# A two-layer decoder on one core: VectorE's and ScalarE's layer loops written out, the last layer's unused halves left out, and five moves of work

## The chip, the core and the metric

The kernel runs on one core of one Trainium2 chip. The core has a matrix engine (TensorE, PE in the rows; its weight loads are PEld), three engines for elementwise work (VectorE or DVE, ScalarE or ACT, GpSimd or POOL) and a queue engine that issues transfers (SyncE or SP). Each runs its own program; they wait for one another by semaphores. The metric is the device time of one execution in microseconds (us), as the median of several runs.

## The reference

The input is a sequence of 256 tokens with 1024 features, in float32. Each of the two layers computes this (batch, heads and shapes shortened):

```python
for l in range(DEPTH):                                  # DEPTH = 2
    sh1, sc1, gt1, sh2, sc2, gt2 = split(silu(c) @ w_ada[l] + b_ada[l], 6)
    h = rms_norm(x, norm1_g[l]) * (1 + sc1) + sh1
    z = h @ w_in[l]                                     # attention, conv, rwkv, gates
    y_att  = diff_attention(z_att) @ w_att_o[l]         # two softmax maps per head
    y_conv = conformer_conv(z_conv)                     # causal convolution, 31 taps
    y_rwkv = rwkv7_time_mix(z_rwkv)                     # delta rule: state update per token
    merged = sum(sigmoid(g) * y for g, y in branches)
    x = x + (1 + gt1) * (merged @ w_out[l])
    h = rms_norm(x, norm2_g[l]) * (1 + sc2) + sh2
    x = x + (1 + gt2) * peer_ffn(h)                     # top-16 of 16384 experts, 8 heads
return rms_norm(x, final_g)
```

## The kernel before

**Staging.** All weights come as one stream of blocks of 1 MB. SyncE loads block n of a layer into slot n % 4 of a ring and waits, before each load, until the block that lay in that slot has been used. A layer is: the blocks of the input projection (names Z to Z_GATE, function `project_split`), attention with some gate products between its steps, the output products of attention and convolution, three late gate products (LATE_GATE to LATE_GATE + 2, `project`, L669), the delta-rule mixer, the output products, and then the expert layer, which goes over all 128 x 128 experts: 64 blocks of u (L1178) and 64 of v (L1199).

**Halves.** Many products are made of three passes in a fast matmul format: a number is split into a rounded part (hi) and the remainder (lo), and hi x hi, lo x hi and hi x lo are added in PSUM. ScalarE makes hi (a copy, `block_hi`, `part_hi`), VectorE makes lo (a subtraction, `block_lo`, `part_lo`). The same holds for the normalised input: `shift_hi` and `shift_lo` write zh_hi and zh_lo, and `shift` writes hT, the same values as plain float32. After the last layer hT is the output.

**Order.** There is no scheduler: each engine's program is written by hand, in the order in which it runs, and waits on semaphores. Before the change the layers are a hardware loop (`Fori`) on every engine: one program for a layer, run twice, with a branch back.

**The places that the change touches.**

- Last attention blocks: eight blocks u = 0 to 7. TensorE transposes two maps (L824), ScalarE copies them (L1334), TensorE multiplies them with v (L839), ScalarE squares and copies the result (L1340, L1341). Behind block 6 ScalarE copies the hi of two gate blocks (`part_hi`, L1271), with the load of the Sqrt table between them (`root_table`). TensorE's products with these (`split_block`, L747) lie behind the transposes of block 7.
- Bonus sums: eight matmuls of `rkk` (L925) into PSUM banks 4 to 7, which wait for ScalarE's copies of what lay there before (L1395, semaphore pre_copied) and for VectorE's product (bonus_prod). VectorE multiplies the sums by v (L2037). Behind L925 stand the projection LATE_GATE + 2 (L669), the transposes to token rows (L940) and ScalarE's copies of those; VectorE then centres the rows (L2047, L2048).
- First expansions: the mixer solves small triangular systems, of four heads at a time over two halves of the tokens, in groups g = 0 to 3 of eight matrices. For each matrix `mask_pairs` (VectorE, L2007) masks a product out of PSUM, and an expansion spreads a small inverse, loaded into `small_inverse` from DRAM, into XY. For g = 0 VectorE does the expansions (L2054), four behind each four masks; for g = 1 to 3 GpSimd does (`expand`, L2383). GpSimd's `level_part` (L2394) masks the same matrices for the first step of the solve. TensorE's `z1` (L986, four matrices at a time) waits for both. Behind the masks VectorE runs `substitute`, the small inverses of the second half.
- Turn of the layers: the accumulator of the expert layer is copied (L1609, L1611 on ScalarE, L2357 on VectorE), transposed, added to x, and the norm of the next layer is taken: squares, sums, root, `modulate` (L1630), then `shift_hi` (L1248), `block_lo` of block 0 (L1645), `shift_lo` (L1638) and `shift` (L1252). `block_hi` of block 0 stands behind the root. All engines tell GpSimd that they have left the layer (`layer_past`), which clears the semaphores and lets them go on (`layer_next`).
- End of the program: the same lines run behind the last layer; SyncE sends hT out in two transfers.

## Time and profile before

| what | value |
|---|---|
| median of 3 runs (lowest, highest) | 2755.24 us (2753.5, 2755.48) |
| the profiled execution, and its span | 2758.55 us, 2756.8 us |
| busy share of the span | PE 97%, DVE 84%, ACT 47%, POOL 20% |
| chain that ended last | PE 79%, DVE 16%, ACT 2%, DMA 2%, issue 1% |
| transfers | 593.81 MB, 215 GB/s on average |
| instructions | 51,079 |

Busy shares are averages over stages with different limits; a matmul's end is modelled, so a busy PE is not PE at its peak. The chain is followed back from the last instruction, at each step to what released it. Idle time of an engine off the chain costs nothing.

### The profile page before, as it was taken

To read this page: it belongs to the slowest core of one execution; us is meant where nothing else is said; L and a number is where in the kernel's file an instruction comes from. 1 tells how busy PE (TensorE), PEld (TensorE's weight loads), DVE (VectorE), ACT (ScalarE), POOL (GpSimd) and SP (SyncE) were. 2 spreads that over 40 slices of the span, in tenths; PEclk is the share of its full clock that TensorE was granted. 3 is DMA by queue.
4 is the path that set the end of the run, shared out by engine and by line. 5 is a ranking of instruction groups with operands and counts; after the bars stand their busy time and mean duration, and the time that the engine had idled before them with its cause. 6 is when DMAs were issued, how large, how long until landed. Compare 5 with 4: busy or idle time off the path is not lost.

```text
span 2756.8 us, 51079 instructions
## 1 busy us (share of the span) xinstructions
PE 2667.1 (97%) x19538; PEld 2429.1 (88%) x19538; DVE 2317.5 (84%) x4150; ACT 1303.6 (47%) x2150; POOL 561.9 (20%) x354
## 2 busy tenths in 40 slices
PE   6999998999999999999999999999999999999998
PEld 6998887899999997787899988788999999877776
DVE  7998887779988768888879998868899887788887
ACT  4543522444567863333355344224455777433334
POOL 0000002120876740000000000030228676100000
PEclk9999999999999999999999999999999999999998
DMA  7553460556888788878745535435468887878885
GB/s 294 190 188 123 151 222 11 189 218 215 219 247 265 216 262 290 282 272 290 244 150 185 183 115 199 138 108 185 184 225 237 250 251 211 287 279 282 289 285 187
DMA packets 258987, 593.81 MB, mean 215 GB/s; under 512 B 82608, under 2 KB 198064, under 8 KB 200240
## 3 DMA queue, kind: packets, MB, share of 16 engines
q1 hardware_dynamic: 192656, 572.74, 59.4%
q0 software_dynamic: 36864, 0.15, 2.7%
q10 hardware_dynamic: 29216, 17.57, 2.2%
q8 instruction: 158, 2.59, 0.4%
q14 instruction: 93, 0.76, 0.1%
HBM read 537.27 MB, written 53.08 MB: 214 GB/s over the span
## 4 chain that ended last, share of the span: by engine, by line
PE 79%; DVE 16%; ACT 2%; DMA 2%; issue 1%; POOL 0%; DVEq 0%; SPq 0%; POOLq 0%; ACTq 0%
PE ps L1199 26%; PE ps L1178 20%; PE ps L707 13%; PE ps L669 6%; DVE u_lo L2174 2%; PE ps L795 2%; DMA ring<-in_stream 1%; PE ps L747 1%; PE ps L1187 1%; DVE region L1754 1%; PE ps L957 1%; DVE region L2225 1%; DVE region L2234 1%; DVE region L2228 1%; DVE region L2235 1%
## 5 line engine op out<-in xcount | busy, mean ns | idle before, releaser
L1178 PE MATMUL ps<-h_hi,u_hi 128*128 128x256 f32 x2048 | 574.6, 281 | 3.3 <-DVE u_lo L2174 3.0
L1178 PE MATMUL ps<-h_hi,u_lo 128*128 128x256 f32 x2048 | 572.5, 280 | 0.0
L1178 PE MATMUL ps<-h_lo,u_hi 128*128 128x256 f32 x2048 | 571.3, 279 | 0.0
L2426 POOL DMA_INDIRECT gate_rows<-route x256 | 470.7, 1839 | 280.2 <-DVE route L2288 124.7
L2174 DVE TENSOR_TENSOR u_lo<-ring,u_hi 128x1024 fp32r<-128x1024 f32 x256 | 312.5, 1221 | 107.4 <-ACT u_hi L1541 104.1
L1178 PEld LDWEIGHTS ps<-h_hi,u_hi 128*128 128x128 f32 x2048 | 383.5, 187 | 7.0 <-DVE u_lo L2174 6.7
L1178 PEld LDWEIGHTS ps<-h_lo,u_hi 128*128 128x128 f32 x2048 | 384.9, 188 | 0.0
L1178 PEld LDWEIGHTS ps<-h_hi,u_lo 128*128 128x128 f32 x2048 | 384.3, 188 | 0.0
L1562 ACT ACTIVATE u_hi<-ring 128x1024 fp32r<-128x1024 f32 x192 | 204.0, 1063 | 324.1 <-PE ps L1199 324.1
L2181 DVE TENSOR_TENSOR u_lo<-ring,u_hi 128x1024 fp32r<-128x1024 f32 x192 | 234.8, 1224 | 51.0 <-ACT u_hi L1562 50.8
L1541 ACT ACTIVATE u_hi<-ring 128x1024 fp32r<-128x1024 f32 x256 | 269.2, 1052 | 0.0
L1199 PE MATMUL ps<-u_hi,w_hi 128*128 128x512 f32 x768 | 242.7, 397 | 0.5 <-DVE w_lo L2318 0.5
L1199 PE MATMUL ps<-u_hi,w_lo 128*128 128x512 f32 x768 | 241.4, 395 | 0.0
L1199 PE MATMUL ps<-u_lo,w_hi 128*128 128x512 f32 x768 | 241.3, 395 | 0.0
L1569 ACT ACTIVATE region<-ps 128x256 f32<-128x256 f32 x256 | 97.0, 379 | 253.2 <-PE ps L1178 246.8
L1754 DVE SCALAR_TENSOR_TENSOR region<-region,prm 128x256 f32<-128x256 f32 x480 | 201.9, 480 | 2.2
L1199 PEld LDWEIGHTS ps<-u_hi,w_hi 128*128 128x128 f32 x768 | 143.1, 188 | 40.1 <-issue 6.7
L1199 PEld LDWEIGHTS ps<-u_hi,w_lo 128*128 128x128 f32 x768 | 144.3, 188 | 34.9
L1199 PEld LDWEIGHTS ps<-u_lo,w_hi 128*128 128x128 f32 x768 | 144.3, 188 | 34.8
L2394 POOL TENSOR_TENSOR ring<-region,cst 128x512 f32<-128x512 f32 x8 | 9.0, 1134 | 777.0 <-DVE region L2007 774.5
L1645 DVE TENSOR_TENSOR zw_lo<-ring,zw_hi 128x2048 fp32r<-128x2048 f32 x67 | 153.1, 2288 | 17.0 <-ACT zw_hi L1266 16.5
L1266 ACT ACTIVATE zw_hi<-ring 128x2048 fp32r<-128x2048 f32 x67 | 128.3, 1918 | 67.4 <-PE ps L707 48.5
(407 smaller groups left out, 5370.9 us busy)
## 6 DMA issues: line engine op xcount, KB each, us to landing
ring<-in_stream SPq DMA_DIRECT2D x456, 1024.0 KB, 7.7
act_rows<-region SPq DMA_DIRECT2D x256, 128.0 KB, 2.0
gate_rows<-rstd ACTq DMA_DIRECT2D x2, 8192.0 KB, 29.7
region<-gate_rows SPq DMA_DIRECT2D x256, 64.0 KB, 3.9
region<-act_rows SPq DMA_DIRECT2D x128, 128.0 KB, 4.3
small_inverse<-act_rows SPq DMA_DIRECT2D x128, 128.0 KB, 4.2
gate_rows<-route POOLq DMA_INDIRECT x256
region<-in_c SPq DMA_DIRECT2D x7, 512.0 KB, 5.6
```

Source lines behind the costliest of these rows:

```text
L669: ins = mm(o[:, a, :], w[:, k, a * P:(a + 1) * P], src[:, k, :], start=k == 0, stop=k == KD - 1)
L707: ins = mm(o[:, a, :], x, y, start=k == 0 and i == 0, stop=k == KD - 1 and i == 2)
L1178: ins = mm(ps[:, c % 4, 0:T], x, y[:, k, :], start=k == 0 and i == 0, stop=k == KD - 1 and i == 2)
L1199: ins = mm(ps[:, 4 + 2 * tt + half, :], x, y[c % V_DEEP][:, half * 512:(half + 1) * 512], start=c == 0 and i == 0, stop=c == CHUNKS - 1 an ...
L1266: A(zw_hi[(n - Z) % 3][:, :, :], blk[n % SLOTS], ACT.Copy).then_inc(S["zw_hi"], 1)
L1541: A(u_hi[:, c % U_DEEP, :], ring[:, n % SLOTS, (c % 2) * D:(c % 2 + 1) * D], ACT.Copy).then_inc(S["u_hi"], 1)
L1562: A(v_hi[c % V_DEEP], ring[:, n % SLOTS, (c % 2) * D:(c % 2 + 1) * D], ACT.Copy).then_inc(S["v_hi"], 1)
L1645: vec.tensor_tensor(zw_lo[:, n % SLOTS], blk[n % SLOTS], zw_hi[(n - Z) % 3][:, :, :].bitcast(F32), ALU.subtract)\
L1754: ins = vec.scalar_tensor_tensor(cy[:, k, :], upad[:, k, tap:tap + T], V("conv_w", tap * KD + k), cy[:, k, :], ALU.mult, ALU.add)
L2174: vec.tensor_tensor(u_lo[:, c % U_DEEP, :], ring[:, slot, (c % 2) * D:(c % 2 + 1) * D], u_hi[:, c % U_DEEP, :].bitcast(F32), ALU.subtract) ...
L2181: vec.tensor_tensor(v_lo[c % V_DEEP], ring[:, slot, (c % 2) * D:(c % 2 + 1) * D], v_hi[c % V_DEEP].bitcast(F32), ALU.subtract).then_inc(S[ ...
L2426: gp.indirect_dma_start(gate_cells, bass.IndirectOffsetOnAxis(ap=gate_at[:, r:r + 1].bitcast(I32), axis=0), gate_weight[:, r:r + 1], None, ...
```

## The change

ScalarE's and VectorE's loops over the layers become Python loops, so that both layers stand in their programs one behind the other (881 and 1465 rows before, 1739 and 2862 after); TensorE, GpSimd and SyncE keep their hardware loops. Behind the last layer `block_hi`, `shift_hi`, `block_lo` and `shift_lo` are left out, since nothing reads what they write, and `shift` waits for `modulate` by itself. Behind the first layer `block_hi(Z)` and `block_lo(Z)` stand ahead of `layer_past`, and so ahead of the accumulator's copies. The bonus sums are put between the two halves of the projection LATE_GATE + 2. The second gate block's hi of the attention stage is copied behind L1334 of block 7, and the Sqrt table is loaded behind all blocks. The expansions of group 0 go from VectorE to GpSimd.

```diff
@@ TensorE
                 pre_pairs(2, 3)
-                pe.wait_ge(S["pre_copied"], 8)
-                pe.wait_ge(S["bonus_prod"], 1)
-                for k in range(KD):
-                    ins = mm(ps[:, 4 + k // 2, k % 2 * T:(k % 2 + 1) * T], head_ones, rkk[:, k, :], start=True, stop=True)
-                ins.then_inc(S["bonus_mm"], 1)
-                project(LATE_GATE + 2, hT)
+                def bonus_sums():
+                    pe.wait_ge(S["pre_copied"], 8)
+                    pe.wait_ge(S["bonus_prod"], 1)
+                    for k in range(KD):
+                        ins = mm(ps[:, 4 + k // 2, k % 2 * T:(k % 2 + 1) * T], head_ones, rkk[:, k, :], start=True, stop=True)
+                    ins.then_inc(S["bonus_mm"], 1)
+                project(LATE_GATE + 2, hT, amid=bonus_sums)
@@ ScalarE
-            def shift():
+            def shift(turn):
                 for k in range(KD):
+                    act.wait_ge(S["h_scaled"], k + 1)
                     A(hT[:, k, :], sqx[:, k, :], ACT.Identity, bias=ada[:, k:k + 1]).then_inc(S["h_ready"], 1)
...
-            with act.Fori(0, DEPTH) as l:
+            for l in range(DEPTH):
...
                     if u + 2 < 8:
                         att_exp(u + 2)
+                    if u == 7:
+                        part_hi(MIX_O - 1, gw_hi[1])
                     act.wait_ge(S["att_out"], u + 1)
...
                         part_hi(MIX_O - 2, gw_hi[0])
-                        root_table()
-                        part_hi(MIX_O - 1, gw_hi[1])
+                root_table()
                 act.wait_ge(S["att_sums"], 1)
...
                 act.wait_ge(S["early_cleared"], 1)
+                if l < DEPTH - 1:
+                    block_hi(Z)
                 layer_past(act)
...
                 norm_root(0)
-                block_hi(Z)
-                shift_hi(0)
-                shift()
+                if l < DEPTH - 1:
+                    shift_hi(0)
+                shift(0)
                 layer_next(act, l)
@@ VectorE
-            with dve.Fori(0, DEPTH) as l:
+            for l in range(DEPTH):
...
-                for half in range(2):
-                    mask_pairs(0, *range(half * 4, half * 4 + 4))
-                    if half == 0:
-                        dve.wait_ge(small_in, 16 * (P // SUB))
-                    for j in range(4):
-                        ins = vec.tensor_tensor(*expansion(0, half * 4 + j), ALU.mult)
-                    ins.then_inc(S["expanded"], 1)
+                mask_pairs(0, *range(GRP))
...
                 next_gains(prm_in)
+                if l < DEPTH - 1:
+                    block_lo(Z)
                 layer_past(dve)
...
                 rows_recip(0)
-                first_norm()
+                if l < DEPTH - 1:
+                    first_norm(False)
+                else:
+                    modulate(0)
                 layer_next(dve, l)
@@ GpSimd
                 def expand(g, half):
-                    pool.wait_ge(S["z1_mm"], ((g - 1) * LEVELS + 2) * 2 + half + 1)
-                    pool.wait_ge(S["dxy_added"], (g - 1) * DXY + 4 + 2 * half + 2)
+                    if g:
+                        pool.wait_ge(S["z1_mm"], ((g - 1) * LEVELS + 2) * 2 + half + 1)
+                        pool.wait_ge(S["dxy_added"], (g - 1) * DXY + 4 + 2 * half + 2)
                     pool.wait_ge(small_in, 16 * (P // SUB) * (g // 2 + 1))
...
                 pool.wait_ge(used, taken(LATE_GATE + 2))
+                expand(0, 0)
+                expand(0, 1)
                 for g in range(4):
```

`first_norm(block)` is `modulate(0)`, then `block_lo(Z)` if block is true, then `shift_lo(0)`.

The order of instructions at three places, before and after. The lines are those of each kernel (after, a line is 3 to 11 higher); x8 means eight such instructions in a row.

TensorE ahead of the delta-rule mixer, before: late gate products (L669 from hT), pair products (L913), bonus sums (L925), transposes (L940), pairs (L957).

```order
L669 MATMUL ps<-hT,ring 128x256 x16
L913 MATMUL ps<-region 128x128 x16
L669 MATMUL ps<-hT,ring 128x256 x16
L913 MATMUL ps<-region 128x128 x16
L925 MATMUL ps<-region,cst 128x256 x8
L669 MATMUL ps<-hT,ring 128x256 x16
L940 MATMUL ps<-cst,region 128x128 x32
```

The same engine and place after:

```order
L669 MATMUL ps<-hT,ring 128x256 x16
L913 MATMUL ps<-region 128x128 x16
L669 MATMUL ps<-hT,ring 128x256 x8
L928 MATMUL ps<-region,cst 128x256 x8
L669 MATMUL ps<-hT,ring 128x256 x8
L944 MATMUL ps<-cst,region 128x128 x32
```

The bonus sums (L925, now L928) moved half a projection back.

VectorE at the start of the mixer, before: centring (L2047, L2048), masks (L2007), expansions (L2054), then the substitution (from L1986).

```order
L2047 TENSOR_REDUCE small<-region 128x16
L2048 SCALAR_TENSOR_TENSOR region<-small,region 128x1024
L2007 TENSOR_TENSOR region<-ps,cst 128x512 x4
L2054 TENSOR_TENSOR region<-small_inverse,cst 128x2x64 x4
L2007 TENSOR_TENSOR region<-ps,cst 128x512 x4
L2054 TENSOR_TENSOR region<-small_inverse,cst 128x2x64 x4
L1986 MEMSET route 128x256
```

The same engine and place after:

```order
L2056 TENSOR_REDUCE small<-region 128x16
L2057 SCALAR_TENSOR_TENSOR region<-small,region 128x1024
L2016 TENSOR_TENSOR region<-ps,cst 128x512 x8
L1995 MEMSET route 128x256
L1997 MEMSET route 128x16
```

GpSimd in the same place after (before, the row of L2392 with x8 that comes first here was not there):

```order
L2392 TENSOR_TENSOR region<-small_inverse,cst 128x2x64 x8
L2403 TENSOR_TENSOR ring<-region,cst 128x512 x4
L2392 TENSOR_TENSOR region<-small_inverse,cst 128x2x64 x8
L2403 TENSOR_TENSOR hT<-region,cst 128x512
L2403 TENSOR_TENSOR hT<-hot,cst 128x512
```

The eight expansions of group 0 left VectorE and stand ahead of GpSimd's first masks.

ScalarE behind attention block 6, before: hi copies of two gate blocks (L1271), copy of the maps of block 7 (L1334), its results (L1340, L1341).

```order
L1271 ACTIVATE gw_hi_58<-ring 128x2048
L1238 ACT_TABLE_LOAD
L1238 ACTIVATE spare<-cst 128x1
L1271 ACTIVATE gw_hi_59<-ring 128x2048
L1334 ACTIVATE region<-ps 128x512
L1340 ACTIVATE region<-ps 128x2x128
L1341 ACTIVATE region<-ps 128x2x128
L1354 ACTIVATE small<-ps,cst 128x16
```

The same engine and place after:

```order
L1276 ACTIVATE gw_hi_58<-ring 128x2048
L1339 ACTIVATE region<-ps 128x512
L1276 ACTIVATE gw_hi_59<-ring 128x2048
L1347 ACTIVATE region<-ps 128x2x128
L1348 ACTIVATE region<-ps 128x2x128
L1242 ACT_TABLE_LOAD
L1242 ACTIVATE spare<-cst 128x1
L1360 ACTIVATE small<-ps,cst 128x16
```

The copy of the maps moved ahead of the second hi copy, and the table load behind the results.

## Rows read from the trace of the kernel before

**Rows 1.** Timeline, last attention block: start us, us, engine, line, operation [idle before <-releaser]

```profile
289.24 1.28 ACT L1238 ACT_TABLE_LOAD   x1
...
289.37 3.15 PE L747 MATMUL ps<-zh_hi,gw_hi 128*128 128x256 f32 x16
...
290.64 1.90 ACT L1271 ACTIVATE gw_hi<-ring 128x2048 fp32r<-128x2048 f32 x1
...
292.45 0.58 ACT L1334 ACTIVATE region<-ps 128x512 f32<-128x512 f32 x1
...
293.08 1.16 PE L839 MATMUL ps<-region 128*128 128x128 f32 x8 [0.56 <-ACT region L1334]
```

**Rows 2.** Timeline, bonus sums

```profile
402.29 3.72 PE L925 MATMUL ps<-region,cst 128*128 128x256 f32 x16 [1.25 <-ACT region L1395]
...
405.85 7.07 PE L669 MATMUL ps<-hT,ring 128*128 128x256 f32 x32
...
408.25 2.28 DVE L2037 TENSOR_TENSOR region<-ps,region 128x2048 f32<-128x2048 f32 x1
```

**Rows 3.** Timeline, first masks, expansions and solve step

```profile
419.42 2.48 DVE L2007 TENSOR_TENSOR region<-ps,cst 128x512 f32<-128x512 f32 x4
420.76 3.27 PE L957 MATMUL ps<-region 64*128 64x256 f32 x16 [2.42 <-DVE region L2007]
...
422.06 1.20 POOL L2394 TENSOR_TENSOR ring<-region,cst 128x512 f32<-128x512 f32 x1 [384.43 <-DVE region L2007]
...
425.91 2.70 DVE L2054 TENSOR_TENSOR region<-small_inverse,cst 128x128 f32<-128x128 f32 x4
...
426.27 0.68 PE L986 MATMUL ps<-region,ring 64*64 64x64 f32 x16
...
428.76 0.68 PE L986 MATMUL ps<-region,ring 64*64 64x64 f32 x16 [1.81 <-DVE region L2054]
```

**Rows 4.** One line's instructions, L2054 in layer 0: duration ns min/median/max

```profile
L2054 DVE TENSOR_TENSOR region<-small_inverse,cst x8: 278/286/1201, 421.8 to 428.3; 128x128 f32<-128x128 f32 x8
```

**Rows 5.** Timeline, GpSimd's expansions of group 1 and VectorE's masks beside them

```profile
442.26 3.02 POOL L2383 TENSOR_TENSOR region<-small_inverse,cst 128x128 f32<-128x128 f32 x8 [11.63 <-PE ps L984]
...
443.30 1.29 DVE L2007 TENSOR_TENSOR hot<-ps,cst 128x512 f32<-128x512 f32 x2
```

**Rows 6.** One line's instructions, ScalarE's loads of the small inverses, 415 to 420

```profile
L499 ACTq DMA_DIRECT2D small_inverse<-small_inverses x4: 309/506/508, 416.5 to 417.9; - x4
...
DMA to landing us min/median/max: 1.9/2.4/2.5
```

**Rows 7.** Turn of the layers: load of block 0, timeline, TensorE's loop branch (ns)

```profile
L635 SPq DMA_DIRECT2D ring<-in_stream x1: 343/343/343, 1367.9 to 1367.9; - x1
...
DMA to landing us min/median/max: 4.7/4.7/4.7
...
1380.78 1.03 ACT L1609 ACTIVATE region<-ps 128x1024 f32<-128x1024 f32 x1 [8.68 <-PE ps L1199]
...
1382.17 0.69 DVE L2357 COPY region<-ps 128x512 f32<-128x512 f32 x1 [4.56 <-PE ps L1199]
...
1391.41 3.30 ACT L1248 ACTIVATE zh_hi<-region,ada 128x256 fp32r<-128x256 f32 x8 [0.23 <-DVE region L1630]
...
1397.82 3.70 ACT L1266 ACTIVATE zw_hi<-ring 128x2048 fp32r<-128x2048 f32 x2
...
L770 PEldq COMPARE_BRANCH  x1: 3359/3359/3359, 1390.0 to 1390.0; - x1
```

**Rows 8.** Timeline, end of the program

```profile
2747.20 3.30 ACT L1248 ACTIVATE zh_hi<-region,ada 128x256 fp32r<-128x256 f32 x8 [0.23 <-DVE region L1630]
...
2750.40 3.29 ACT L1252 ACTIVATE hT<-region,ada 128x256 f32<-128x256 f32 x8
```

**Rows 9.** Instruction queues of the page: packets, MB, share of 16 engines

```profile
q8 instruction: 158, 2.59, 0.4%
q14 instruction: 93, 0.76, 0.1%
```

9 lines of the change are left out of this document (5 added, 4 removed).

## The prediction, made before the changed kernel was run

> **What bounds the kernel now.** I read the chain that ended last first: most of it is TensorE, a smaller part VectorE (the shares stand in the table above). So an edit counts only where TensorE stands still, or where VectorE, ScalarE or a transfer takes over from it. The timeline then shows what happens at the five places that the diff touches: the last attention block [rows 1], the bonus sums [rows 2], the first expansions [rows 3], the turn from layer 0 to layer 1 [rows 7] and the end of the program [rows 8]. The first three occur once per layer, two times in all, and look alike in both; the rows are those of layer 0. The bracket in a row is the thing to read: the idle time of that engine just before, and who ended it. TensorE has three such gaps at edited places: 0.56 us before L839, 1.25 us before L925 and 1.81 us before the second L986.
>
> The sum is made against the profiled execution: 2758.55 us, with a span of 2756.8 us in it. It lies 3.3 us over the median of the runs, 2755.24 us. All savings lie inside the span, so I subtract them from the median.
>
> **Last attention block (ScalarE).** Before, ScalarE puts the second weight copy (290.64, 1.90 us) ahead of L1334, the copy of the transposed maps, which therefore starts at 292.45 [rows 1]. The transposes it reads are TensorE's work ahead of L747, so they are there at 289.4. After, L1334 comes first and would run from about 289.4 to 290.0. L839 then follows TensorE's own work: the 16 matmuls of L747 that began at 289.37 end 0.56 us before L839 starts. So 0.56 us go and no more, since TensorE is busy up to there. The weight copy starts at 290.0, earlier than before, and the Sqrt table load (1.28 us) moves to where ScalarE waits for the sums of the heads; if that cover were gone it would cost 1.28 us. Bounds 0 to 0.56; I take 0.56, the gap itself.
>
> **Bonus sums (TensorE).** Before, L925 waits 1.25 us for ScalarE's copies, with the whole projection L669 behind it [rows 2]. From 402.29 to 412.92 TensorE then works without a gap, 10.63 us. After, the first half of the projection (half of 7.07 us) starts where the gap began, at 402.29 - 1.25 = 401.04, and covers the copies, which are there at 402.29. The same 10.63 us end at 411.67: gain 1.25 us. What is late next: VectorE's L2037 reads the bonus sums. They would be there at 401.04 + 3.5 + 3.6 = 408.1, and up to 408.3 if the pieces overlap less; L2037 began at 408.25 [rows 2], so it slips by 0.1 us at most. It is 2.28 us long and ends at 410.6, a us before TensorE's transposes need it at 411.67. ScalarE's gate and copies and VectorE's centring behind it hang on the end of the projection and move along. Bounds 1.0 to 1.25; I take 1.25.
>
> **First expansions (VectorE to GpSimd).** Before, VectorE does four masks (L2007), four expansions (L2054), four masks, four expansions, and TensorE's second half of L986 waits 1.81 us for the last [rows 3]. An expansion takes 0.28 us by itself, but up to 1.20 us [rows 4]; the last four took 2.70 us instead of 1.1. After, GpSimd does all eight ahead of its first L2394. Eight of its own expansions take 3.02 us [rows 5]. They start when the small inverses are in: ScalarE issues the last load at 417.9, and it lands within 2.5 us [rows 6], at 420.4. On the old clock that gives 423.4 for the eight and, with 1.20 us more, 424.6 for the first L2394; TensorE wants it at 426.27. Slack 1.7 us. The second L2394 needs the eighth mask. Without expansions between them the masks would end at 419.42 + 2 x 2.48 = 424.4, but the last two need TensorE's L957, which ends at 424.03; so 425.3, and 426.5 with the second L2394. TensorE reaches the second half at 426.95. It no longer waits: 1.81 us gone, and not more, since it is busy from 420.76 on. The masks don't suffer beside GpSimd: two of them took 1.29 us while expansions ran there [rows 5], half of four in 2.48 us [rows 3]. Bounds 0 (GpSimd late) to 1.81; I take 1.81.
>
> The rows show a shared resource: VectorE's expansions, with both inputs in SBUF, stretch from 0.28 to 1.20 us beside L2394, and masks from PSUM don't. The Trainium skill, "SBUF — State Buffer", section "Who interferes with whom", says that a VectorE instruction with two SBUF inputs contends with a GpSimd instruction that reads SBUF, and that the loser blocks fully. The trace agrees, and the rule speaks against this edit in one point: VectorE's substitution, next after the masks, now stands beside three L2394. From the rows that is three blocks of 0.9 us, 2.8 us; but it starts at 425.3 instead of 428.6, 3.3 us earlier, so it ends no later than before. By the rule and without it the sum is the same.
>
> **Turn of the layers.** ScalarE's copy of block 0 (1.9 us) and VectorE's remainder of it move ahead of the accumulator's copies, into time that was idle: 8.68 us before L1609, 4.56 us before L2357. The load that they wait for is issued at 1367.9 and lands 4.7 us later [rows 7], so the copy would end near 1374.5, six us before L1609 starts. Nothing is late behind it. What does it bring? ScalarE's L1248 waited for VectorE's modulation, not for the copy [rows 7], and TensorE could start its first product only after its own loop branch, 3.36 us from 1390.0 on, and that loop stays. So 0.
>
> **Loops written out.** ScalarE's first copy of the next layer follows its previous instruction without idle time (no bracket at 1397.82) [rows 7]: its branch was hidden. VectorE then waits for ScalarE. Gain 0.
>
> **End of the program.** In the last layer eight L1248 (3.30 us) stand ahead of the eight L1252 that write the output [rows 8]. After, L1252 runs at the place and pace of L1248, behind the modulation: the last one ends at 2747.20 + 3.30 = 2750.50 instead of 2750.40 + 3.29 = 2753.69, and both output transfers move with it. Gain 3.2 us.
>
> **Sum.** 3.2 + 2 x (0.56 + 1.25 + 1.81) = 3.2 + 7.24 = 10.4 us. 2755.24 - 10.4 = 2744.8 us; the profiled execution would be 2748.1 us.
>
> **Rivals.**
>
> 1. GpSimd late. Its eight expansions end later than reckoned and take VectorE's place as the last wait of L986. For: its first L2394 is queued behind a load and 3 us of work. Against: 1.7 us of slack. If the 1.81 us stay, 3.2 + 2 x 1.81 = 6.8 us: 2748.4 us. Chance 0.10.
>
> 2. The middle gains are swallowed. Each layer has later stretches of VectorE and of block loads on the chain; if those keep their own time, only the end counts: 2755.24 - 3.2 = 2752.0 us. Against: the loads are issued when TensorE frees a slot, and VectorE's pieces wait for TensorE's products, so both move with it. Chance 0.08.
>
> 3. The branches were not hidden. The rows show 3.36 us for TensorE's branch and nothing for ScalarE's. If a branch like TensorE's did delay the first blocks of layer 1, 3.36 us more would go: 2741.4 us. Chance 0.06. The Trainium skill, "Runtime: NRT & Kernel Launch", section "Instruction fetch mechanics", says that a taken branch breaks the sequential prefetch, and that kernels prefer full unrolling for that; TensorE's row agrees, ScalarE's shows no cost.
>
> 4. Slower: the written-out programs run dry. VectorE's and ScalarE's programs are twice as long, and where a fetch comes late on the chain it may cost what TensorE's branch cost, 3.36 us. Three such stalls use up 10.1 of the 10.4 us; a fifth, 16.8 us in all, makes the kernel slower by over 0.2%: 2761.6 us. Against: the instruction queues moved 2.59 + 0.76 MB [rows 9] for 51,079 instructions executed, 66 bytes for each, so the second pass of the loop was fetched as well; straight code is nothing new. Chance 0.05.
>
> **Numbers.** The forecast, 2744.8 us, has 0.71. Low end: the full sum and rival 3, 13.8 us, give 2741.4, so 2741. High end: the end and the bonus sums at their lower bound, 3.2 + 2 x 1.0 = 5.2 us, give 2750.0, and the runs shown spread over 2 us, so 2751. Outside lie rivals 2 and 4 and a little more. A measurement of this kernel can tell about 0.2%, 5.5 us, from no change. Faster: 0.71 + 0.10 + 0.06, less 0.02 for a forecast that falls short, 0.85. Same: rival 2 and that 0.02, 0.10. Slower: rival 4, 0.05.
>
> **What would show it.** In the trace of after: no idle time ahead of the counterparts of L839, L925 and the second L986; VectorE's eight masks in one run of some 6 us with a short break in it; GpSimd's eight expansions, 3 us, done by about the sixth mask; the eight L1252 of the end right behind the modulation; the first product of layer 1 behind a branch as before. It would be wrong if a new wait for GpSimd stands at L986, if L2037 waits for the bonus sums for more than 0.1 us, or if ScalarE or VectorE show idle time that "issue" ended.

## The result, and the profile after

The changed kernel takes 2738.26 us (median of 4 runs, 2735.44 to 2741.26), the kernel before 2755.36 us in the same comparison: a ratio of 0.9936, with a 95% interval of 0.9922 to 0.9950. In a second comparison, beside some of the experiments below, the ratio was 0.9950 (0.9937 to 0.9964). So the change saves about 14 to 18 us. The forecast was 10.4 us, and both medians, 2738.3 and 2740.9 us, lie below the low end of the range, 2741.0 us. The direction and the places were right; the sum was too small by a quarter to two fifths.

The two profiled executions differ by even more: their spans are 2756.8 and 2736.8 us. One pair of executions is not the effect, though. Runs of one and the same kernel spread over some 12 us here (the kernel before: 2750.45 to 2762.39 us in 27 runs), and much of that spread goes with how long TensorE runs at the lower of its two clock levels: its mean granted clock, as a share of full speed, is 0.991 in the fastest of these runs and 0.987 in the slowest.

**The places that were forecast.** First the timeline of the changed kernel at the last attention block, which answers to [rows 1] (start us, us, engine, line, operation, and in brackets the idle time before and who ended it):

```profile
288.12 0.66 PE L824 MATMUL ps<-cst,region 128*128 128x128 f32 x4 [0.69 <-DVE region L1848]
288.94 0.61 ACT L1339 ACTIVATE region<-ps 128x512 f32<-128x512 f32 x1
289.21 2.12 PE L747 MATMUL ps<-zh_hi,gw_hi 128*128 128x256 f32 x16 [0.43 <-ACT gw_hi L1276]
289.42 1.94 ACT L1276 ACTIVATE gw_hi<-ring 128x2048 fp32r<-128x2048 f32 x1
291.17 1.05 PE L839 MATMUL ps<-region 128*128 128x128 f32 x8
...
292.94 1.28 ACT L1242 ACT_TABLE_LOAD   x1
```

The copy of the maps (L1339, L1334 before) runs first, at 288.94, the weight copy behind it, the table load behind the last copies. L839 has no bracket any more. L747 ahead of it waits 0.43 us for the first weight copy; the edit did not bring that wait, which is 1.27 us long where the edit is undone (below). But look at the duration of L747: the same sixteen products take 2.12 us, and 3.15 us in [rows 1]. That is not a wait, and nothing in the diff touches it.

The next rows are the timeline at the bonus sums and the first solve step, which answer to [rows 2] and [rows 3]:

```profile
398.01 3.72 PE L669 MATMUL ps<-hT,ring 128*128 128x256 f32 x16
401.57 3.62 PE L928 MATMUL ps<-region,cst 128*128 128x256 f32 x16
405.02 3.62 PE L669 MATMUL ps<-hT,ring 128*128 128x256 f32 x16
...
405.38 2.28 DVE L2046 TENSOR_TENSOR region<-ps,region 128x2048 f32<-128x2048 f32 x1
...
416.17 2.95 POOL L2392 TENSOR_TENSOR region<-small_inverse,cst 128x128 f32<-128x128 f32 x8 [378.72 <-DMA small_inverse<-small_inverses]
416.47 3.27 PE L961 MATMUL ps<-region 64*128 64x256 f32 x16 [2.41 <-DVE region L2016]
...
419.68 2.60 PE L1070 MATMUL ps<-hT,ring 128*128 128x256 f32 x8
...
419.77 1.29 DVE L2016 TENSOR_TENSOR region<-ps,cst 128x512 f32<-128x512 f32 x2 [0.85 <-PE ps L961]
421.14 1.09 POOL L2403 TENSOR_TENSOR ring<-region,cst 128x512 f32<-128x512 f32 x1 [0.98 <-DVE region L2016]
...
422.21 1.15 PE L990 MATMUL ps<-region,ring 64*64 64x64 f32 x32
```

The bonus sums (L928) stand between the halves of the projection without a bracket. GpSimd's eight expansions take 2.95 us (3.02 were taken from [rows 5]) and end at 419.12, when VectorE's sixth mask (418.93) is just done. L990 is one row of 32 products now, with no wait in the middle, where [rows 3] had two rows with 1.81 us between. That is layer 0, where L961 took 3.27 us. In layer 1 of the same trace L961 took 2.33 us, and there the second half of L990 does wait, for GpSimd:

```profile
1771.44 0.68 PE L990 MATMUL ps<-region,ring 64*64 64x64 f32 x16
1772.49 0.68 PE L990 MATMUL ps<-region,ring 64*64 64x64 f32 x16 [0.37 <-POOL ring L2403]
```

The turn of the layers and the end of the program, same view ([rows 7], [rows 8]), and TensorE's loop branch (duration in ns, lowest, median, highest):

```profile
1384.32 3.75 PE L684 MATMUL ps<-zh_hi,zw_hi 128*128 128x256 f32 x16 [2.91 <-ACT zh_hi L1252]
...
2729.88 3.22 DVE L1638 SCALAR_TENSOR_TENSOR region<-xT,gs,ps 128x256 f32<-128x256 f32 x8 [1.31 <-PE ps L762]
2730.40 3.30 ACT L1257 ACTIVATE hT<-region,ada 128x256 f32<-128x256 f32 x8 [2.03 <-DVE region L1638]
```

```profile
L770 PEldq COMPARE_BRANCH  x2: 83/1801/3519, 1380.5 to 2729.0; - x2
```

The eight L1257 that write the output run right behind the modulation. The first product of layer 1 (L684, 1384.32) still starts when the branch of 3.52 us that began at 1380.5 has ended. Its bracket names ScalarE's L1252, but the first of the eight L1252 started at 1381.96 already.

**What was not forecast.** The view of stretches gives, for each stretch, the length, the busy time of five engines (with the number of instructions) and then PEclk, TensorE's mean granted clock, where 1.00 is the level of 2.4 GHz and 0.5 that of 1.2 GHz. The kernel before, at the attention block, at the projection L669 behind the kk sums, and ahead of the first solve step:

```profile
286.00:294.00 8.00, 6.00 (x36) 5.19 (x34) 6.80 (x13) 6.71 (x8) 0.00 (x0) 0.79 0.55 197
...
355.00:363.00 8.00, 8.00 (x38) 7.01 (x38) 7.93 (x11) 2.84 (x3) 0.00 (x0) 0.79 0.90 356
...
421.00:425.00 4.00, 4.00 (x19) 2.64 (x18) 4.00 (x9) 0.73 (x2) 1.20 (x1) 0.57 0.00 0
```

The same places in the changed kernel:

```profile
286.00:294.00 8.00, 6.14 (x50) 5.76 (x50) 6.80 (x13) 6.96 (x9) 0.00 (x0) 1.00 0.52 197
...
353.00:361.00 8.00, 8.00 (x46) 7.26 (x46) 7.93 (x11) 2.86 (x3) 0.00 (x0) 1.00 0.88 348
...
416.00:422.00 6.00, 5.47 (x24) 3.79 (x24) 5.03 (x11) 1.44 (x4) 4.85 (x10) 0.72 0.00 0
```

Two stretches at 1.2 GHz are gone, one is still there. In the granted clock of the whole trace the kernel before has 51.2 us of such stretches ahead of the last norm (two of 10.2 us, at the turn of the layers and behind the expert layer's norm in layer 0, and nine of 3.4 us), the changed kernel 41.0 us. Ahead of them TensorE waited, or it ran products of one or two columns (the sums of squares L756, the kk sums L890).

To see the effect free of the spread I cut each trace at the same instructions of TensorE. For layer 0 of the changed kernel the cuts are these three rows of the timeline:

```profile
288.12 0.66 PE L824 MATMUL ps<-cst,region 128*128 128x128 f32 x4 [0.69 <-DVE region L1848]
...
386.94 2.06 PE L913 MATMUL ps<-region 64*128 64x128 f32 x32
...
563.57 1.84 PE L756 MATMUL ps<-cst,region 128*128 128x1 f32 x16
```

Segment A runs from the transposes of block 7 (L824) to the first L913, here 98.8 us, and holds the attention edit. Segment B runs from there to the first sums of squares of the expert layer's norm, here 176.6 us, and holds the bonus sums and the expansions. With the experiments there are 19 traces of two layers each. The table leaves out those in whose segment a filler or another edit stands.

| segment, edits in it | layers | mean us (lowest, highest) |
|---|---|---|
| A, attention as before | 12 | 102.2 (101.6, 103.4) |
| A, attention edit | 24 | 100.4 (98.1, 103.0) |
| B, neither edit | 6 | 180.1 (179.5, 181.0) |
| B, bonus sums alone | 4 | 180.2 (179.9, 180.6) |
| B, expansions alone | 4 | 177.9 (177.5, 178.1) |
| B, both | 14 | 176.1 (175.2, 177.2) |

Per layer that is 1.9 us for the attention edit (forecast 0.56) and 4.0 us for the two others together (forecast 1.25 + 1.81 = 3.06). From the last transposes to the end of the program it is 18.5 us without and 14.8 us with the edit of the end, in the mean of 7 and 11 traces: 3.7 us (forecast 3.2). From the accumulator's transposes of layer 0 to segment A of layer 1 it is 264.0 us in the mean of 7 traces with the old turn and 263.9 us in the mean of 10 with the new one: the turn gave 0, as forecast. The sum, 2 x (1.9 + 4.0) + 3.7 = 15.5 us, is what the two comparisons show. The rest of the 20.0 us between the two profiles is spread: from the norm to the second query product the profiled run of before took 24.1 us in layer 0, with 13.7 us at 1.2 GHz; layers with 3.4 us of it take 20.2 to 20.4 us.

The means mix layers in which TensorE ran at different clock levels, and sorted by that they say more. From the first L913 to the first product behind the solve step (L1006, in the changed kernel L1010) the kernel before takes 42.46 us in layer 0 and 42.47 us in layer 1. Of the 14 layers with both edits, the 7 that have a stretch at 1.2 GHz ahead of the solve step, as the kernel before has in both layers, take 39.2 to 39.4 us: 3.0 to 3.3 us less, where 3.06 was forecast. The 7 that have none there take 38.0 to 38.4 us, 4.0 to 4.5 us less. It is alike in segment A. In layers with one stretch at the transposes of block 7 and one some 68 us later it takes 101.6 us with the old order (4 layers) and 100.9 to 101.0 us with the new one (8 layers): 0.6 to 0.7 us less, where 0.56 was forecast. With the later stretch alone it takes 101.6 to 102.4 us (6 layers) and 99.8 us (2 layers). So the forecast holds where TensorE is as slow as in the rows it was read from, and what it lacked came in the other layers.

### The profile page after: what moved, and what is told of

Its sections match the earlier page's. It is cut to its first block, busy times and chain, and to the rows that moved or that the text cites. A ratio compares the mean times of both kernels' runs of the same rounds, so it can differ in the third digit from the quotient of the medians.

```text
span 2736.8 us, 51045 instructions
## 1 busy us (share of the span) xinstructions
PE 2657.6 (97%) x19538; PEld 2421.2 (88%) x19538; DVE 2306.6 (84%) x4125; ACT 1299.0 (47%) x2141; POOL 579.7 (21%) x370
## 4 chain that ended last, share of the span: by engine, by line
PE 67%; DVE 15%; POOL 9%; DMA 4%; issue 3%; ACT 2%; SPq 0%; ACTq 0%; DVEq 0%; POOLq 0%
PE ps L1203 25%; PE ps L707 13%; PE ps L1182 11%; POOL gate_rows L2437 9%; PE ps L669 4%; PE ps L795 2%; DMA ring<-in_stream 2%; PE ps L747 2%; DMA gate_rows<-route 2%; DVE u_lo L2177 1%; PE ps L961 1%; DVE region L1763 1%; DVE region L1726 1%; PE ps L1025 1%; PE ps L1012 1%
## 5 line engine op out<-in xcount | busy, mean ns | idle before, releaser
L2437 POOL DMA_INDIRECT gate_rows<-route x256 | 483.2, 1887 | 277.1 <-DVE route L2291 124.7
L2392 POOL TENSOR_TENSOR region<-small_inverse,cst 128x128 f32<-128x128 f32 x64 | 23.9, 405 | 829.7 <-DMA small_inverse<-small_inverses 760.1
L1271 ACT ACTIVATE zw_hi<-ring 128x2048 fp32r<-128x2048 f32 x66 | 126.4, 1918 | 68.1 <-PE ps L707 48.8
```

What stands on the lines that cost most here:

```text
L1271: A(zw_hi[(n - Z) % 3][:, :, :], blk[n % SLOTS], ACT.Copy).then_inc(S["zw_hi"], 1)
L2437: gp.indirect_dma_start(gate_cells, bass.IndirectOffsetOnAxis(ap=gate_at[:, r:r + 1].bitcast(I32), axis=0), gate_weight[:, r:r + 1], None, ...
```

## The experiments

Each kernel was timed against the kernel before; gains are the ratio times the median of before. The theories: (1) the gain is the idle time that the profile of before shows at the edited places; (2) it is more, since TensorE's clock level goes with what TensorE did before, and a stretch at 1.2 GHz that lies ahead of a wait is hidden by it; (3) the written-out programs or less crowding of VectorE save time elsewhere.

**Loops written out, nothing else.**

```diff
-            with act.Fori(0, DEPTH) as l:
+            for l in range(DEPTH):
...
-            with dve.Fori(0, DEPTH) as l:
+            for l in range(DEPTH):
```

> The kernel before with only VectorE's and ScalarE's loops written out; no work moves. Theory 1 (the time came from waits of TensorE that went, and from TensorE's clock around them): no difference to before, 0 +- 1.5 us, and TensorE's stretches at 1.2 GHz stand about where they stood (288, 356, 421, 571 to 592, 1387 us). Theory 2 (the written-out programs themselves save the 6.7 us that the sum lacks, by branches and fetches that were not hidden): 5 to 7 us faster than before.

Ratio 1.0000 (0.9992 to 1.0009), 12 runs. ScalarE's rows at the turn of the layers (timeline) follow one another without a bracket, as in [rows 7]:

```profile
1391.46 3.29 ACT L1252 ACTIVATE hT<-region,ada 128x256 f32<-128x256 f32 x8
1394.66 3.71 ACT L1266 ACTIVATE zw_hi<-ring 128x2048 fp32r<-128x2048 f32 x2
```

Theory 3 falls for the programs. The profile is instructive in another way: its span is 2751.8 us, 5.0 us less than that of the kernel before, with the same work in the same order. It has 37.5 us of stretches at 1.2 GHz where that had 51.2.

**Parts taken out of the changed kernel.** First the attention edit, by putting the copy and the table load back behind block 6:

```diff
-                    if u == 7:
-                        part_hi(MIX_O - 1, gw_hi[1])
...
                         part_hi(MIX_O - 2, gw_hi[0])
-                root_table()
+                        root_table()
+                        part_hi(MIX_O - 1, gw_hi[1])
```

> The changed kernel with the second weight copy and the Sqrt table load of the attention stage back behind block 6. Theory 1, gap alone: the wait ahead of L839 is back in both layers, 2 x 0.56 = 1.1 us, so 16.0 us faster than before instead of 17.1. Theory 1 with the clock: in layer 0 TensorE's lead changed by 1.9 us at this place, because the 16 products ahead of L839 ran at 2.4 GHz in 2.12 us; with the copy back at 292.45 us they wait for it whatever their clock, so 1.9 + 0.4 = 2.3 us go, and up to 1.6 us more where the projection behind (L669) falls to 1.2 GHz again: 13.2 to 14.8 us faster than before.

Ratio 0.9962 (0.9949 to 0.9975): 10.5 us faster than before, less than either theory forecast, with an interval of 6.9 to 14.1 us. Segment A is back at 102.4 us in both layers. The timeline of TensorE at this place:

```profile
289.80 2.06 PE L747 MATMUL ps<-zh_hi,gw_hi 128*128 128x256 f32 x16 [1.27 <-ACT gw_hi L1276]
...
293.50 1.16 PE L839 MATMUL ps<-region 128*128 128x128 f32 x8 [1.65 <-ACT region L1339]
```

L747 runs at 2.4 GHz here, 2.06 us, and the wait for ScalarE is 1.65 us where [rows 1] show 0.56. The two differences, 1.09 us each, are the same: ScalarE sets the time of L839, and a slow L747 only hides a part of the wait.

Then the expansions, back on VectorE:

```diff
-                mask_pairs(0, *range(GRP))
+                for half in range(2):
+                    mask_pairs(0, *range(half * 4, half * 4 + 4))
+                    if half == 0:
+                        dve.wait_ge(small_in, 16 * (P // SUB))
+                    for j in range(4):
+                        ins = vec.tensor_tensor(*expansion(0, half * 4 + j), ALU.mult)
+                    ins.then_inc(S["expanded"], 1)
...
-                expand(0, 0)
-                expand(0, 1)
```

> The changed kernel with the first eight expansions back on VectorE. By the gap alone 2 x 1.81 = 3.6 us are lost: 13.5 us faster than before. With TensorE's clock as a second cause the wait also shifts the stretches at 1.2 GHz, by up to one of them (3.4 us long, at most 1.7 us of loss) per layer in either direction: 10 to 17 us faster. Theory 3 (VectorE is relieved beyond that place, so that the expert layer's first half gains its 1.1 us per layer): the gain in the stretch 750 to 790 us goes as well, 11.3 us faster, and the lead over before no longer grows there.

Ratio 0.9960 (0.9947 to 0.9974): 11.0 us faster than before, 2.8 to 6.6 us less than the changed kernel's two results, which does not tell the theories apart. Segment B does: at 180.3 and 180.6 us it is 4.2 and 4.5 us over the mean with both edits, so the expansions are worth more here than their wait of 1.81 us per layer. TensorE's timeline tells why (second L961, L990 in two halves, the gate product behind):

```profile
416.48 2.33 PE L961 MATMUL ps<-region 64*128 64x256 f32 x16 [2.42 <-DVE region L2016]
...
424.48 0.68 PE L990 MATMUL ps<-region,ring 64*64 64x64 f32 x16 [3.13 <-DVE region L2063]
```

The wait is 3.13 us, not 1.81. In [rows 3] the second half started at 428.76 and the second L957 at 420.76: 8.00 us. Here it is 424.48 - 416.48, 8.00 us again. VectorE sets this time, and the wait is what TensorE's own work leaves of it. In the kernel before L957 ran at 1.2 GHz, 3.27 us, and here at 2.4 GHz, 2.33 us; L1066 took 2.37 there and L1070 1.99 here. So 1.3 us of the price of the expansions stood in TensorE's slowness. Theory 3 falls for VectorE as well: from the first u products of the expert layer to the accumulator's transposes it is 741.1 us in the mean of the 14 layers with these expansions on VectorE and 741.2 us in the 24 with them on GpSimd.

The copies of block 0, back behind the norm (`block_hi` and `block_lo` moved back):

> The changed kernel with the copy and the remainder of block 0 back behind the norm at the turn of the layers. The prediction's step: nothing waits for them, so no difference to the changed kernel, 17.1 us faster than before. Rival: at the turn the changed kernel lost 1.76 us, since TensorE stayed at 1.2 GHz for 13.7 instead of 10.2 us; if the moved copies are the cause of that, 1.8 us come back here: 18.9 us faster. If instead VectorE's remainder of block 0 delays the first products of layer 1, 1 to 2 us are lost: 15 to 16 us faster.

Ratio 0.9944 (0.9930 to 0.9957), 15.4 us faster than before, within the changed kernel's own two results. The moved copies bring nothing that can be measured. The stretch at the turn was 13.7 us long here too, so they are not its cause.

The bonus sums, back ahead of the projection:

```diff
-                project(LATE_GATE + 2, hT, amid=bonus_sums)
+                bonus_sums()
+                project(LATE_GATE + 2, hT)
```

> The changed kernel with the bonus sums back ahead of the projection. By the gap alone 2 x 1.25 = 2.5 us are lost: 11 to 14 us faster than before. Coupled waits: the stretch at 421 us is back behind this wait and no longer hidden by a wait for the expansions, 1.25 + 1.7 us per layer, up to 5.9 us lost: 8 to 11 us faster than before.

Ratio 0.9951 (0.9937 to 0.9964), 13.5 us faster than before: the time agrees with the gap alone and lies outside the 8 to 11 us of the coupled waits, but its interval, 9.9 to 17.4 us, reaches into both, so it cannot tell the theories apart. Segment B can: 177.5 and 178.0 us, 1.7 us over the mean with both edits, and a stretch at 1.2 GHz lies ahead of the solve step in both layers.

**Parts put into the kernel before, alone and together.** The edits are those of the diff.

> The kernel before with the attention stage's part of the change alone (second weight copy behind L1334 of block 7, Sqrt table behind all blocks). By the gap of the profile before: 2 x 0.56 = 1.1 us faster. By the gap with TensorE's clock: the last L839 came 4.8 us behind the transposes of block 7 with TensorE at 1.2 GHz and 5.6 us with it at 2.4 GHz, so ScalarE set that end and the gap was small only because TensorE was slow; without ScalarE's copy L839 comes 3.0 us (2.4 GHz) to 4.0 us (1.2 GHz) behind them, 0.8 to 2.6 us per layer; the L898 products come 73.5 us behind the transposes where no stretch at 1.2 GHz lies between, 75 to 78.4 where one or two do, 77.1 to 77.9 in the kernels with the old order: 2 to 6 us faster in all.

> The kernel before with the move of the first eight expansions from VectorE to GpSimd alone. By the gap of the profile before: 2 x 1.81 = 3.6 us faster. By the gap with TensorE's clock: with the expansions on VectorE the second half of the z1 products (L986) stands 8.00 us behind the second L957 run whether TensorE ran at 1.2 GHz there (wait 1.81 us) or at 2.4 GHz (wait 3.13 us), so VectorE sets it; without them TensorE needs 6.3 us (1.2 GHz) or 4.8 us (2.4 GHz): 1.7 to 3.2 us per layer, 3.4 to 6.4 us in all.

> The kernel before with the bonus sums amid the projection alone. Additive theory (each edit gives its own gap): 2 x 1.25 = 2.5 us faster. Theory of the coupled waits (a wait that is closed only takes its own time away if the next wait does not grow, and TensorE's stretches at 1.2 GHz move from a place where a wait hides them to one where they count): closing this wait also removes the stretch at 421 us that lay ahead of the wait for VectorE's expansions, that wait grows from 1.81 to about 3.1 us, and a stretch may follow it (as in the run with the expansions undone, at 425 us): 0 +- 1.5 us.

> The kernel before with the bonus sums amid the projection and the first expansions on GpSimd, nothing else. Additive theory: the bonus sums 2.5 us, the expansions 3.8 us as measured alone: 6.3 us faster than before. Coupled waits: without the wait for the expansions the missing stretch at 421 us is worth up to 1.7 us in each layer, on top: 8 to 10 us faster than before.

> The kernel before with the attention move, the bonus sums amid the projection and the expansions on GpSimd; the loops, the turn of the layers and the end of the program as before. Additive theory: 2.0 + 0.8 + 3.8 = 6.6 us by the single runs, 7.2 us by the gaps of the profile before. Coupled waits: what the changed kernel has (13.8 to 17.1) less the end (3.2 to 4.2 us): 10 to 13.5 us faster than before.

Gains: attention alone 1.9 us (ratio 0.9993, 0.9984 to 1.0002), expansions alone 3.9 us (0.9986, 0.9977 to 0.9995), bonus sums alone 0.8 us (0.9997, 0.9988 to 1.0006). Bonus sums and expansions together 6.9 us (0.9975, 0.9966 to 0.9984), where the parts add up to 4.7 us; all three 10.7 us (0.9961, 0.9947 to 0.9974), where they add up to 6.6 us. The intervals are too wide to show by themselves that the sum is more than its parts. Segment B shows it: the bonus sums give -0.1 us alone and 1.8 us once the expansions are moved; the expansions give 2.2 us alone and 4.1 us once the bonus sums are moved.

How a wait of 1.25 us can be closed for nothing is seen in TensorE's timeline with the bonus sums alone:

```profile
419.41 2.33 PE L961 MATMUL ps<-region 64*128 64x256 f32 x16 [2.42 <-DVE region L2011]
421.67 1.99 PE L1070 MATMUL ps<-hT,ring 128*128 128x256 f32 x8
423.59 0.68 PE L990 MATMUL ps<-region,ring 64*64 64x64 f32 x16
427.41 0.68 PE L990 MATMUL ps<-region,ring 64*64 64x64 f32 x16 [3.13 <-DVE region L2058]
428.02 1.41 PE L961 MATMUL ps<-region 64*128 64x256 f32 x8
429.36 3.36 PE L1070 MATMUL ps<-hT,ring 128*128 128x256 f32 x8
```

Counted from the first L913 the second half of L990 comes at 37.54 us instead of 38.86: 1.32 us earlier, as forecast. L961 and L1070 ahead of it run at 2.4 GHz. But the wait is 3.13 us now, and behind it L1070 takes 3.36 us instead of 1.99: the stretch at 1.2 GHz has moved from ahead of the wait, where the wait hid it, to behind it. The first product after that (L1010) comes at 42.78 us, where it came at 42.46 us before. The 1.3 us are given back at once, in both layers.

With the expansions alone there is no wait to hide the stretch ahead of L986:

```profile
422.95 3.27 PE L957 MATMUL ps<-region 64*128 64x256 f32 x16 [2.41 <-DVE region L2007]
426.15 2.48 PE L1066 MATMUL ps<-hT,ring 128*128 128x256 f32 x8
428.56 1.15 PE L986 MATMUL ps<-region,ring 64*64 64x64 f32 x32
```

L957 and L1066 are slow, and L986 waits for nothing but them. With both edits, here in the run without the attention edit, the same three rows are short:

```profile
419.85 2.33 PE L961 MATMUL ps<-region 64*128 64x256 f32 x16 [2.42 <-DVE region L2015]
422.11 1.99 PE L1070 MATMUL ps<-hT,ring 128*128 128x256 f32 x8
424.04 1.37 PE L990 MATMUL ps<-region,ring 64*64 64x64 f32 x32
```

From the second L957 (or L961) to L986 (or L990) it is 4.2 us here and 5.6 us above. With both edits the stretch is missing in 7 of 14 layers, and there up to the whole 1.32 + 3.13 = 4.45 us are gained: the first L1010 comes at 38.0 us (38.4 in one layer) instead of 42.46.

**Is the clock the cause, or only there beside it?** Products whose result nobody reads, put into a wait, change nothing but what TensorE does. First with the expansions back on VectorE, in the wait of 3.13 us (`range(12)`, then `range(6)`):

```diff
+                        if g == 0 and lev == 0 and half == 1:
+                            for k in range(12):
+                                mm(ps[:, 6, 0:T], ident, hT[:, k % KD, :], start=True, stop=True)
```

> The changed kernel with the first expansions back on VectorE, as in the run before, but with twelve products of 128x256 (12 x 0.226 = 2.7 us, their result is not read) in TensorE's wait of 3.13 us for them. The work on the path is the same. If TensorE's clock follows what it did before, the stretch at 1.2 GHz that came behind this wait (425 us, 3.4 us long, 1.7 us of loss per layer) goes or moves, and the z1 and dxy products behind it (L1010) come 4.6 instead of 5.2 us behind the second z1 half: about 1 to 1.7 us per layer in the trace, 2 to 3.4 us faster than the run with the expansions undone, 12 to 13.5 us faster than before. If the clock does not follow it: no difference to that run, 10 us faster than before.

I had sized this wrongly. Such a product is two instructions of 0.227 us, so twelve take 5.45 us and push the second half of the solve step back by 2.2 us in layer 0 and by 3.8 us in layer 1, where a stretch ahead of the first half adds 1.6 us. The kernel is only 1.4 us faster than before (0.9995, 0.9986 to 1.0004), 9.6 us less than without the filler, far more of a loss than the 0.5 and 2.2 us by which the first L1010 is still late. One thing can be read from it all the same: the stretch behind the wait is missing in both layers, and by the first L1010 1.6 us of the delay are caught up in each. With six products:

> The changed kernel with the first expansions back on VectorE and six products of 128x256 (0.454 us each, 2.7 us; their result is not read) in TensorE's wait of 3.13 us for them. If TensorE's clock follows what TensorE did before: the stretch at 1.2 GHz behind this wait (425 and 1784 us, 1.64 us of loss, which the too long filler already removed in both layers) stays away, and nothing else is late: 3.3 us faster than the run with the expansions undone, 13 us faster than before. If the clock does not follow it, or a stretch comes behind the next wait in its place: as that run, 10 us faster than before.

```profile
422.42 0.68 PE L993 MATMUL ps<-region,ring 64*64 64x64 f32 x16
423.03 2.86 PE L981 MATMUL ps<-hT,cst 128*128 128x256 f32 x12
426.24 0.68 PE L993 MATMUL ps<-region,ring 64*64 64x64 f32 x16 [0.35 <-DVE region L2066]
426.85 1.13 PE L961 MATMUL ps<-region 64*128 64x256 f32 x8
427.92 1.99 PE L1073 MATMUL ps<-hT,ring 128*128 128x256 f32 x8
```

Locally theory 2 holds: the gate product behind the wait takes 1.99 us, where it took 2.96 us in the run without filler, and segment B is 178.6 us in both layers instead of 180.3 and 180.6. The first L1010 comes 41.14 and 41.15 us behind the first L913, not 42.78 us: with the stretch kept away, the 1.32 us of the bonus sums are no longer given back. But the kernel was expected to be 13 us faster than before, and is 6.3 us faster (0.9977, 0.9966 to 0.9987), no better than without filler. In this trace the norm behind segment B has 10.2 us at 1.2 GHz in each layer, 3.4 us in the run without filler, and takes 23.1 us instead of 20.4. The run with twelve products had 13.7 us there in layer 0, and 24.7 us. So a stretch that is kept away at one place may come back at the next. Whether the fillers cause that, one trace of each cannot say; it stays open, and with it why these two kernels are slower than the one without filler.

The same in the changed kernel, in its waits of 2.41 us (five products) and 1.84 us (four):

> The changed kernel with five products of 128x256 (2.27 us) in TensorE's wait of 2.41 us for the third mask and four (1.82 us) in its wait of 1.84 us for GpSimd's mask of group 1; their result is not read. If the stretches at 1.2 GHz that follow these waits (417 and 445 us, 1793 us in layer 1) stay away and TensorE is what sets the end there: 1.7 us for each, 3 to 5 us faster than the changed kernel, 17 to 21 us faster than before by the pooled runs. If VectorE or GpSimd set the end there, or the stretch moves to the next wait: no difference to the changed kernel, 14 to 17 us faster than before.

Ratio 0.9940 (0.9927 to 0.9954), 16.5 us: no difference to the changed kernel in time. Segment B has no stretch at all any more and takes 174.8 and 174.9 us, 1.3 us under the mean with both edits. Segment A had two stretches in each layer and took 100.9 us. Two other tries at a better kernel: one used real work, the first quarter of the last gate product, in the wait of 2.41 us:

```diff
                 for s in range(0, GRP, 2):
+                    if s == 4:
+                        pe.wait_ge(S["tok_T_copied"], 8)
+                        last_gate(0)
                     pairs(0, s)
-                pe.wait_ge(S["tok_T_copied"], 8)
-                last_gate(0)
```

> The changed kernel with the first quarter of the last gate product (L1070, 1.99 us of TensorE at 2.4 GHz) moved into TensorE's wait of 2.41 us for VectorE's third mask, where nothing ran. By the gap alone VectorE's eighth mask (421.06) and GpSimd's part behind it (422.23) set the second half of z1, which began at 422.8: 0.5 us per layer, 1 us in all. If the wait is also what TensorE's stretch at 1.2 GHz (417.5 us, 3.4 us long) follows, that stretch goes, the masks 7 and 8 no longer wait 0.85 us for TensorE, and 1 to 1.5 us per layer are gained: 19 to 20 us faster than before instead of 17.

Ratio 0.9943 (0.9929 to 0.9956), 15.7 us, no more than the changed kernel. The wait shrank to 0.49 us and the stretch there went, but L990 then waited 1.41 and 0.45 us for GpSimd. The other took the sums of squares into 128 columns:

```diff
-                        ins = mm(ps[:, 4, tt:tt + 1], sqx[:, k, tt * P:(tt + 1) * P], ones[:, 0:1], ...
+                        ins = mm(ps[:, 4, tt * P:(tt + 1) * P], sqx[:, k, tt * P:(tt + 1) * P], ones, ...
```

> The changed kernel with the sums of squares of the three norms taken into 128 equal columns instead of one; the results are the same and a product of 128 columns takes 0.114 us like one of a single column. If the stretches at 1.2 GHz behind the norms (575, 1377, 1923, 2728 us in the changed kernel) come from what TensorE does in the sums, they get shorter: the 32 products of the sums take 3.7 instead of 5.1 us at the turn and at the end, and the first products behind them up to 2 us less each: 2 to 6 us faster than the changed kernel, 19 to 23 us faster than before. If they come from the waits around the sums alone, no difference: 17 us faster than before.

Ratio 0.9936 (0.9922 to 0.9950), 17.6 us: no gain that can be told from the changed kernel. The stretch at the turn was 6.8 us long, 13.7 us in the first profile of the changed kernel, but 6.8 us also in its second one, so nothing follows from that. A stretch of 13.7 us at 27 us is new in this trace.

The changed kernel again:

> The changed kernel once more, unchanged, beside the others: 17 us faster than before (the interval of the first comparison was 13.8 to 21.5). It tells how far its first profile, with 41 us of stretches at 1.2 GHz ahead of the end where the kernel before had 51, is typical.

Ratio 0.9950 (0.9937 to 0.9964), 13.8 us; 37.5 us of stretches at 1.2 GHz. The first result was at the better end.

Last, fillers in all waits of segments A and B, and the kk sums in 32 columns:

```diff
+                        if u == 7:
+                            mm(ps[:, 2, 0:T], ident, K("pair_mask")[:, 0:T], start=True, stop=True)
                         head_sums(u - 1)
+                    for k in range((0, 0, 0, 0, 0, 2, 1, 1)[u]):
+                        mm(ps[:, 2, 0:T], ident, K("pair_mask")[:, 0:T], start=True, stop=True)
...
-                                ins = mm(ps[:, 7, j:j + 2], ..., head_ones[:, 0::HN], start=True, stop=True)
+                                ins = mm(ps[:, 7, 16 * j:16 * j + 32], ..., head_ones[:, 0::4], start=True, stop=True)
```

> The changed kernel with the fillers of the run before (five products in the wait for the third mask, four in the wait for GpSimd) and single products of 128x256 (0.454 us, not read) in TensorE's waits of the attention blocks 5 to 7 (1.18, 0.63, 0.75 and 0.69 us); and the kk sums (L890), 3.7 us of products of two columns, taken into 32 columns of which 2 are read. Segments by the rows so far: from the transposes of block 7 to the first L913 98.2 to 98.9 us without a stretch at 1.2 GHz, 100.9 us with two; from there to the norm of the expert layer 174.8 us without, 175.3 to 177.2 with one or two. If the stretches follow what TensorE did just before: 98.5 and 174.8 us in both layers, 5 to 7 us faster than the changed kernel, 20 to 23 us faster than before. If they only move on to the next place (the norm, the projections behind it): 15 to 17 us faster than before, as the changed kernel.

Ratio 0.9927 (0.9913 to 0.9940): 20.1 us faster than before, the fastest of all kernels here, though its interval overlaps those of the changed kernel (0.9922 to 0.9950, 0.9937 to 0.9964), so the time alone does not show a gain. Its trace has 23.9 us of stretches at 1.2 GHz ahead of the last norm, against 41.0 and 37.5 us. Segment B is 174.8 and 175.0 us, without a stretch; segment A 99.7 us with one, still at the projection behind the kk sums, and 98.1 us with none. The granted clock ahead of the solve step and behind the wait for GpSimd, where the changed kernel showed 0.72 (416 to 422 us) and 0.80 (440 to 448 us; columns as above):

```profile
414.00:420.00 6.00, 5.88 (x34) 4.32 (x33) 5.98 (x9) 3.30 (x8) 3.87 (x9) 1.00 0.15 14
440.00:448.00 8.00, 7.91 (x117) 6.54 (x112) 7.48 (x17) 1.21 (x4) 3.81 (x4) 1.00 0.01 2
```

These products do no useful work, and take nothing off any other engine's path. So in segment B what TensorE does in its waits decides whether a stretch follows: all 14 layers with both edits and no filler have one or two there, all four with both waits filled have none. For segment A that is not shown. One of its two filled layers has a stretch, and of the 24 layers with the attention edit and no filler 8 have none ahead of the L898 products either.

## Why the prediction was wrong by a third, step by step

- **Reading of the bound, and the places:** right but for one wait. In layer 0 all three waits are gone as forecast. In layer 1 a smaller one stands in the place of the third, at L990: 0.37 us for GpSimd, with TensorE at 2.4 GHz.
- **Attention block:** the step that failed. "So 0.56 us go and no more, since TensorE is busy up to there" took the 3.15 us of L747 as TensorE's own work. They were that work at 1.2 GHz; at 2.4 GHz it is 2.12 us. Besides, the stage behind it up to the L898 products had a stretch at 1.2 GHz in all 12 layers with the old order, and in 16 of the 24 with the new one; whether the edit keeps it away is not shown. Measured: 1.9 us per layer in the mean, between -0.8 and 4.1 us by the stretches that a layer happens to have.
- **Bonus sums:** the term of 1.25 us is right as a shift (1.32 us at the second half of L990) and wrong as a price. Alone it is given back 5 us later, by a stretch behind the next wait.
- **Expansions:** GpSimd's price was as reckoned (2.95 us for 3.02), but its slack of 1.7 us was counted on a TensorE at half its clock: at 2.4 GHz TensorE comes earlier and waits for it, 0.37 us in layer 1. "1.81 us gone, and not more, since it is busy from 420.76 on" failed in the same way: TensorE was busy at half its clock for much of that time. The wait at 2.4 GHz is 3.13 us. Together with the bonus sums the measured value is 4.0 us per layer instead of 3.06: 3.0 to 3.3 us where a stretch lies ahead of the solve step, 4.0 to 4.5 us where none does.
- **VectorE's substitution beside GpSimd:** right, it is not late. The rule cited for it from the Trainium skill ("SBUF — State Buffer", "Who interferes with whom") shows in the changed kernel too: a product of 128x4 elements at 421.56 took 0.69 us while L2403 ran, the next of 128x9, with L2403 at rest, 0.17 us.
- **Turn of the layers, loops:** right, 0 and 0. The Trainium skill's preference for full unrolling ("Runtime: NRT & Kernel Launch", "Instruction fetch mechanics") brought nothing for these two engines: ratio 1.0000.
- **End of the program:** 3.2 us forecast, 3.7 us measured in the mean of the traces. Of these, 0.5 us lie in the sums of squares ahead of the edited rows (4.3 us in the mean without the edit, 3.9 with it), which go with the clock; the rest is the forecast. In the first pair of profiles they took 4.84 and 3.73 us.
- **Rivals:** of the first, GpSimd late, a small part came (0.37 us of 1.81, in one layer of the profile); the other three did not. The fifth, that the sum is more than its parts, was not among them.
- **Range:** it took the spread of runs from three runs, 2 us. Over 27 runs it is 12 us.

What stays open is when a stretch falls behind a wait and when not. It is missing in some layers and there in others of the same kernel, and without fillers the runs don't tell by what.

## What to carry to other kernels

The idle time ahead of a waiting engine is not a fixed price of the wait. Here it was the price, within 0.3 us, where TensorE stayed as slow as in the profile it was read from. At most the price is the time that the other engine sets, less the waiting engine's work at its full speed, and TensorE came close to that where it ran at 2.4 GHz. So look at the durations of that work in the same rows, and at the granted clock over them, before writing "and no more". Where two waits stand close behind one another, cost them together, since closing the first may only lengthen the second. And when the runs of one kernel spread by more than the effect, cut the traces at the same instructions and compare segments: two layers in each of a few traces told here what the timing alone could not.

## What was not expected of the hardware

- The same products of TensorE take 2.12 or 3.15 us, and 1.99 or 3.36 us, by the clock level granted at that time, and a wait just ahead or behind hides or exposes the difference.
- Two executions of the same work differ by 5.0 us (2756.8 and 2751.8 us of span) with 51.2 and 37.5 us of stretches at 1.2 GHz.
- Fourteen unread products in the waits of each layer, beside wider kk sums, made the changed kernel no slower (ratio to before 0.9927 against 0.9936 and 0.9950, with overlapping intervals). Segment B lost its stretches at 1.2 GHz and 1.2 us in each layer.
